# A Mamba-2 and Conformer layer on eight cores: the decay product reads the scores from PSUM, and the transposes of x move to the samples' PSUM bank

### What is the reference?

```python
xdt = xc * dtc[..., None]
seg = cum[:, :, :, None] - cum[:, :, None]
mask = jnp.tril(jnp.ones((q, q), dtype=bool))[:, :, None, None]
decay = jnp.exp(jnp.where(mask, seg, -jnp.inf))
cb = jnp.einsum('bcqgn,bckgn->bcqkg', cc, bc)
y_intra = jnp.einsum('bcqkgr,bckgrp->bcqgrp', cb[..., None] * decay, xdt)
decay_end = jnp.exp(cum[:, :, -1:] - cum)
st = jnp.einsum('bcqgn,bcqgrp->bcgrpn', bc, xdt * decay_end[..., None])
```

### What was edited?

VectorE's masked copy of the scores (cbm) is dropped: the decay product reads bank 4 directly. The scores therefore stay in bank 4 until the last product of their unit, and the transposes of x go to bank 2, among the samples' steps. One table now gives the order of all writers of bank 2; each waits for the reader of the one before. TensorE issues the transposes of x at the start of slot 7, ahead of the second half of z and of the last chunk's products; before, they stood behind these. VectorE's operation that reads them (xdt) stays in slot 7 behind its work on the last chunk.

```diff
-    cbm = sb("cbm", [128, 4, 128], F32, pb)
...
+    def bank2_table():
+        out = []
+        for n in range(-1, 32):
+            for s in range(8):
+                if n < 31 and s == 7:
+                    out.append((("ptx", n + 1, 0), dve_done, ("xdt", n + 1)))
+                if n >= 0 and (n % 4, s) in STEP_AT:
+                    g, (k, i) = n // 4, STEP_AT[n % 4, s]
+                    by, what = {"f": (act_done, ("zs_s", g)), "c": (act_done, ("xact_s", g)), "x": (dve_done, ("Bt_s", g)),
...
+                    out.append(((k, g, i), by, what))
+        return out
+
+    bank2 = bank2_table()
+    bank2_at = {key: n for n, (key, _, _) in enumerate(bank2)}
+
+    def bank2_free(*key):
+        n = bank2_at[key]
+        return (bank2[n - 1][1], bank2[n - 1][2]) if n else (dve_done, ("vt", 33))
...
             def btok(u):
                 e.wait_ge(*act_done["ev", "c", u, 2])
                 if u:
-                    e.wait_ge(*dve_done["xdt", u - 1])
+                    e.wait_ge(*dve_done["MT", 4 * u - 1])
...
             def xtok(u):
-                e.wait_ge(*dve_done["cbm", u])
+                e.wait_ge(*act_done["ev", "c", u, 1])
+                by, what = bank2_free("ptx", u, 0)
+                e.wait_ge(*by[what])
                 for c in range(4):
                     for j in range(2):
-                        ins = e.transpose(v3(psb(4), 4)[:, c, j * 128:(j + 1) * 128], xact[u % 2][:, j, c * 128:(c + 1) * 128], identb)
+                        ins = e.transpose(v3(psb(2), 4)[:, c, j * 128:(j + 1) * 128], xact[u % 2][:, j, c * 128:(c + 1) * 128], identb)
                 ins.then_inc(*pe_done.up("ptx", u))
...
             def step(g, k, i):
                 w = v3(wtile("wg", g), 8)
-                by, what = step_free(g, k, i)
+                by, what = bank2_free(k, g, i)
                 e.wait_ge(*by[what])
...
+                    if n + 1 < 32 and s == 7:
+                        xtok(n + 1)
                     if n + 1 < 32:
                         for k, j in PP_SLOTS[s]:
                             item(k, n + 1, j)
...
-                    if n + 1 < 32 and s == 7:
-                        xtok(n + 1)
                     if 0 <= n < 32 and (n % 4, s) in STEP_AT:
                         step(n // 4, *STEP_AT[n % 4, s])
...
             def mt(u, c):
                 n = 4 * u + c
                 e.wait_ge(*act_done["E", n])
-                e.wait_ge(*dve_done["cbm", u])
+                e.wait_ge(*pe_done["pcb", u])
                 if n >= 2:
                     e.wait_ge(*pe_done["py", n - 2])
-                e.tensor_tensor(out=MT[c % 2], in0=Et[c % 2], in1=cbm[:, c:c + 1, :].broadcast_to([128, 4, 128]), op=ALU.mult).then_inc(
+                e.tensor_tensor(out=MT[c % 2], in0=Et[c % 2], in1=ps[4][:, 128 * c:128 * c + 128].unsqueeze(1).broadcast_to([128, 4, 128]), op=ALU.mult).then_inc(
                     *dve_done.up("MT", n))
...
-                        if s == 6:
-                            e.wait_ge(*pe_done["pcb", n + 1])
-                            if n >= 0:
-                                e.wait_ge(*dve_done["MT", 4 * n + 3])
-                            e.tensor_tensor(out=cbm, in0=v3(ps[4], 4), in1=tri.unsqueeze(1).broadcast_to([128, 4, 128]), op=ALU.mult).then_inc(
-                                *dve_done.up("cbm", n + 1))
                         if s == 7:
                             e.wait_ge(*pe_done["ptx", n + 1])
-                            e.tensor_tensor(out=ahq(xdt[(n + 1) % 2]), in0=psb(4).rearrange("p (a h q) -> p a h q", a=4, h=4),
+                            e.tensor_tensor(out=ahq(xdt[(n + 1) % 2]), in0=psb(2).rearrange("p (a h q) -> p a h q", a=4, h=4),
                                             in1=bcall(dtv, n + 1, 64), op=ALU.mult).then_inc(*dve_done.up("xdt", n + 1))
```

More of the change, by code:

```diff
@@ L365, in build_pass @@
                (3, 2): ("ms", 0), (3, 3): ("S", 7)}
[L367 to L377, removed]
+    def bank2_table():
[7 more added lines that the diff above has]
+                    by, what = {"f": (act_done, ("zs_s", g)), "c": (act_done, ("xact_s", g)), "x": (dve_done, ("Bt_s", g)),
+                                "b2": (act_done, ("cdc", g)), "b1": (dve_done, ("cb_s", g)), "y1": (dve_done, ("yacc", g)),
+                                "Y": (dve_done, ("ya", g, i)), "S": (dve_done, ("S", g, i)), "yt": (dve_done, ("t1_s", g)),
+                                "ms": (act_done, ("rsl", g))}[k]
+                    out.append(((k, g, i), by, what))
[5 more added lines that the diff above has]
+        return (bank2[n - 1][1], bank2[n - 1][2]) if n else (dve_done, ("vt", 33))
     def bch(t, u, c, width):
```

### Where does the old version spend its time?

How to read it: one execution, slowest core, us unless ns; L and a number is a source line. 1 busy time by engine, 2 the same in 40 slices (tenths; PEclk the granted TensorE clock), 3 DMA queues, 4 the chain that set the end, 5 groups by cost and what they waited for, 6 DMA issues and landing times.

```text
span 1833.9 us, 31508 instructions; the slowest of 8 cores (1814.5 to 1833.9 us)
## 1 busy us (share of the span) xinstructions
PE 1521.5 (83%) x9624; PEld 841.1 (46%) x9784; DVE 822.9 (45%) x1539; ACT 826.8 (45%) x1836; POOL 541.2 (30%) x556
## 2 busy tenths in 40 slices
PE   4677989899798798887887878888787799999976
PEld 4644555365554354453544444444444344444432
DVE  0032233537635656565654655647666311111135
ACT  0033143234666666666666667566565211111134
POOL 2000000000024534544544545435445000122235
PEclk9976778968879999999999999989999799999988
DMA  9943142332111422415134250332403532321246
GB/s 200 248 124 81 47 99 38 85 78 41 35 36 23 112 51 70 101 42 117 33 81 93 48 120 22 90 88 45 107 16 87 170 87 41 81 35 35 41 131 225
DMA packets 121835, 151.59 MB, mean 83 GB/s; under 512 B 25774, under 2 KB 101806, under 8 KB 117290
## 3 DMA queue, kind: packets, MB, share of 16 engines
q1 hardware_dynamic: 108714, 103.52, 18.5%
q0 software_dynamic: 12960, 46.04, 15.2%
HBM read 154.90 MB, written 43.56 MB: 108 GB/s over the span
## 4 chain that ended last, share of the span: by engine, by line
PE 61%; ACT 10%; DVE 9%; issue 9%; POOL 5%; DMA 4%; DVEq 0%; SPq 0%; POOLq 0%; ACTq 0%
PE ps L571 11%; PE ps L736 9%; PE ps L442 8%; PE ps L738 6%; PE ps L567 5%; PE ps L768 3%; PE ps L406 2%; PE ps L480 2%; DMA wa<-w_ada 2%; PE ps L500 2%; PE ps L481 2%; PE ps L604 2%; DVE ynst L1258 1%; ACT xact L896 1%; POOL yg L1558 1%
## 5 line engine op out<-in xcount | busy, mean ns | idle before, releaser
L571 PE MATMUL ps<-hT,rb 128*128 128x512 bf16 x1463 | 362.1, 390 | 5.8 <-issue 1.5
L571 PEld LDWEIGHTS ps<-hT,rb 128*128 128x128 bf16 x1536 | 144.2, 100 | 157.0 <-issue 25.8
L910 ACT ACTIVATE Et<-ps,dt_all 128x128 f32<-128x128 f32 x512 | 144.3, 388 | 70.3 <-PE ps L604 56.2
L1221 DVE TENSOR_TENSOR MT<-Et,cbm 128x512 bf16<-128x512 f32 x128 | 151.2, 1183 | 43.8 <-ACT Et L910 42.5
L567 PE MATMUL ps<-xpad,Dg 128*128 128x512 bf16 x504 | 134.6, 407 | 41.3 <-ACT xact L896 37.3
L1021 ACT ACTIVATE sgc<-ps 128x512 f32<-128x512 f32 (+1 forms) x80 | 41.0, 523 | 257.8 <-PE ps L738 256.9
L442 PE MATMUL ps<-wv,hT 128*128 128x512 bf16 (+1 forms) x526 | 148.3, 448 | 2.3 <-issue 1.3
L1229 DVE TENSOR_TENSOR ytmp<-ps,dt_all 128x256 f32<-128x256 f32 x128 | 54.2, 423 | 211.2 <-PE ps L622 207.9
L1462 POOL TENSOR_TENSOR Hd<-HT,dt_all 128x256 f32<-128x256 f32 x128 | 88.4, 691 | 183.0 <-DVE HT L1233 150.3
L738 PE MATMUL ps<-hT,rb 128*128 128x512 bf16 (+1 forms) x637 | 127.4, 342 | 0.2
L736 PE MATMUL ps<-yn,rb 128*128 128x512 bf16 x498 | 113.8, 379 | 9.0 <-DVE sgc L1367 7.2
(11 more groups left out here) (238 smaller groups left out, 2863.5 us busy)
## 6 DMA issues: line engine op xcount, KB each, us to landing
h0f<-st_h SPq DMA_DIRECT2D x64, 256.0 KB, 3.6
o_hs<-h0f SPq DMA_DIRECT2D x64, 256.0 KB, 2.8
wa<-w_ada SPq DMA_DIRECT2D x12, 1024.0 KB, 11.3
rb<-w_wg POOLq DMA_DIRECT2D x8, 1536.0 KB, 12.3
xt<-xp SPq DMA_DIRECT2D x16, 512.0 KB, 8.1
h0T<-st_hT POOLq DMA_DIRECT2D x32, 256.0 KB, 4.3
ynd<-ynst SPq DMA_DIRECT2D x32, 256.0 KB, 2.2
yn<-ynd SPq DMA_DIRECT2D x4, 2048.0 KB, 20.9
```

Source lines behind the costliest of these rows:

```text
L571: ins = e.matmul(bank, lhsT=w[:, kc, c0_:c0_ + 128], rhs=hT[:, kc, blk(s)], start=(kc == 0), stop=(kc == 7))
L910: ins = e.activation(out=Et[c % 2][:, h, :], in_=ps[5 + c % 2][:, h * 128:(h + 1) * 128], func=AF.Exp, bias=ncum[:, 4 * s + c, 4 * g + h:4 ...
L1221: e.tensor_tensor(out=MT[c % 2], in0=Et[c % 2], in1=cbm[:, c:c + 1, :].broadcast_to([128, 4, 128]), op=ALU.mult).then_inc(*dve_done.up("MT ...
```

### How long did it take before?

| what | value |
| --- | --- |
| time, median of 3 | 1828.29 us (1827.09 to 1903.55) |
| profiled execution | 1835.42 us, span 1833.9 us on the slowest core |
| spans of the cores | 1814.5 to 1833.9 us |
| TensorE (PE) busy | 1521.5 us, 83% |
| VectorE (DVE) busy | 822.9 us, 45% |
| ScalarE (ACT) busy | 826.8 us, 45% |
| GpSimd (POOL) busy | 541.2 us, 30% |
| chain that ended last | PE 61%, ACT 10%, DVE 9%, issue 9%, POOL 5%, DMA 4% |
| from 890 to 990 us, in the units | PE 84.68, DVE 59.95, ACT 63.21, POOL 46.84 us busy of 100; clock 0.94 |

### What was predicted before the run?

TensorE, about 83% busy, was taken to set the end of the 32-unit stage. The terms summed as 1828 + 80 - 19 - 28 - 5 = 1856 us; the prediction was 1858 us, range 1832 to 1880.

### Did it help?

The edit cost 4.5% of the run time.

The changed kernel takes 1911.04 us (median; 1907.37 to 1913.62) against 1827.69 us before: 1.0453 times the time, 95% interval 1.0423 to 1.0483. It is slower by about 83 us. Comparisons leave out runs in which one die ran at a visibly lower clock.

The account below looks back on a forecast made before the run.

Parts of the forecast that it names:

- three terms it subtracted as gains: In the 32 units: 19 us of Bm waits absorbed, 28 us from the quicker decay product, 5 us from a better clock.
- The cost of the order: TensorE, slots 6 and 7: waits before x's transposes and for xdt, about 3.3 us a unit, 80 us over 24 units.
- What later waits absorb: TensorE's waits for Bm, 3.4 us seven times: start from the same xdt, so later TensorE absorbs about 19 us.
- What the quicker product gives back: TensorE's waits before the mean-square product, 24.9 us behind xpad and some 16 behind ytok and sq: 28 us back.
- The clock: TensorE in the units: a few us (5) may return by a better clock in the pauses.
- The sum: Whole kernel: 1828 + 80 - 19 - 28 - 5 = 1856 us; the prediction then given was 1858 us.
- The other end it named: In the units, late chains catch up and nearly all TensorE waits vanish: about 1825 us; no separate chance stated.
- The stage: The stage of the 32 units, where TensorE, about 83% busy, sets the end and VectorE is some 60% busy.

### Why was the prediction wrong?

The main cause of the 83 us is the order in which one PSUM bank was shared. The transposes of x were put ahead of the last chunk on TensorE, but VectorE still read them (xdt) behind its three operations on that chunk; so the samples' step of slot 7, next in line for the bank, held up the in-order TensorE for about 2.6 us in 24 of 32 units, and a lower clock behind these pauses made its work longer. With VectorE's read alone moved ahead of the chunk, the changed kernel took 1834.39 us instead of 1911.04, the waits for it fell from 61.8 us to nothing, and TensorE's busy time fell by 35.4 us (795.0 to 759.6, core 1). With the transposes in bank 7 in place of the samples' bank 2, and the product from PSUM, the kernel took 1789.66 us, faster than the 1827.69 of before.

The prediction had this main cause and the price of its waits right; the steps that failed are two of the three terms it subtracted as gains, 28 us for the quicker product and 5 us for the clock. Its terms, one by one:

- **The cost of the order (forecast 80 us): right.** From one unit of the trace before, 2.45 us were read for the step of slot 7, and 0.5 to 1.3 us were estimated for the transposes; the changed kernel waited 61.8 + 22.3 = 84.1 us.
- **What later waits absorb (forecast 19 us): right in kind, too small.** The wait of the samples' state step for its input from GpSimd (Bm) went from 27.1 us to none. That TensorE came later accounts for at least a part of it: with xdt made first, where TensorE does not come later, 7.3 us of this wait were left, and GpSimd's Bm had become quicker as well (1285 to 1079 ns).
- **What the quicker product gives back (forecast 28 us): the first step that failed.** The product did become quick, 1183 to 682 ns on average, but the wait that was to shrink, TensorE's wait before it sums the squares of the output (the mean-square product), went from 44.3 to 48.5 us, and stayed at 49.2 with the transposes in bank 7. The prediction counted this wait as one that a quicker decay product shortens, since it hangs on VectorE, GpSimd and ScalarE in turn; the timeline of the changed kernel (core 1) shows that the decay product is not part of that chain:

```profile
1014.59 0.61 PE L644 MATMUL ps<-KB,ytok 128*128 128x128 bf16 x8
...
1015.49 0.41 DVE L1249 TENSOR_TENSOR ytok<-ytmp,ps 128x256 bf16<-128x256 f32 x1
...
1015.82 1.40 DVE L1258 SCALAR_TENSOR_TENSOR yg<-xact,KF,ps 128x512 f32<-128x512 bf16 x2
...
1017.13 0.68 DVE L1233 TENSOR_TENSOR MT<-Et,ps 128x512 bf16<-128x512 f32 x1
1017.42 2.12 POOL L1564 TENSOR_TENSOR yg<-yg,zs 128x1024 f32<-128x1024 f32 x1 [1.09 <-DVE yg L1258]
1019.15 0.28 PE L626 MATMUL ps<-xdt,MT 128*128 128x64 bf16 x4
...
1019.70 1.15 ACT L942 ACTIVATE sq<-yg 128x512 bf16<-128x512 f32 x2 [2.24 <-PE ps L634]
...
1020.75 1.07 ACT L903 ACTIVATE xpad<-ps 128x512 bf16<-128x512 f32 x2
1021.58 0.59 PE L650 MATMUL ps<-sq,onesb 128*128 128x512 bf16 x2 [1.93 <-ACT xpad L903]
```

The chain is: TensorE's transposes of the output (L644), VectorE's yg, GpSimd's yg of 2.12 us, ScalarE's squares, and behind them in ScalarE's order the evictions of xpad, the first of which frees the bank. (The bracket of sq names TensorE's L634, whose semaphore moved last, at 1019.65; what sq needs in the code and had to wait for is GpSimd's yg, done at 1019.54.) The product (L1233) starts behind VectorE's yg and is done at 1017.81, 1.3 us before TensorE uses it at 1019.15. Making the product shorter moves nothing in the chain of this unit.
- **The clock (forecast 5 us back from the pauses): wrong in sign.** The 5 us stood on no row. TensorE's busy time in the units rose by 27.7 us for the same work. 49.5 us more of it ran at half clock (80.2 to 129.7 us); if work at half clock takes twice as long, that is an estimated 25 us of the 27.7. The mask matmuls, which come right behind the pause, have 14.9 us of the rise: the granted clock was 0.55 in the 2.8 us behind a pause of 2.43 us, and the large mask took 0.61 us instead of 0.39. With the pauses of slot 7 taken away the masks were back at 101.6 us (105.4 before, 120.3 with the pauses), and the work at half clock at 52.0. The Trainium skill, "TensorE: Matmul & The Clock Gate", section Terms, says that a monitor of the engine's busyness can gate its clock to half; the 0.55 behind a nearly empty stretch agrees with that.
- **The sum.** Forecast 80 - 19 - 28 - 5 = +28 us. Measured in the units: 84.1 - 27.1 + 4.2 (mean-square product) + 27.7 (longer busy time, chiefly the clock) - 4.8 (other waits) = +84.1 us. Two terms failed, and both had been entered as gains: each is some 32 us off, and together they are more than the 56 us by which the sum is short. The forecast of 1858 us also stands 2 us above its own sum.
- **The other end it named (about 1825 us: in the pauses the late chains catch up, and nearly all of TensorE's waits vanish): it did not come.** Beside the 84.1 us of new waits, 119.8 us of the 147.5 were left.
- **The stage was read too short.** It was taken for 700 to 1430 us; on core 1 it begins at 518. The wait for Bm was for that reason read as 23.5 us where the whole stage has 27.1 on core 1 and 27.4 on core 0, the core of the rows. The wait behind xpad, read as 24.9 us, comes to 25.6 over the whole stage of core 0; core 1, with 36.4, puts more of the same wait down to xpad. This isn't what failed.

The quicker product was not worthless. Where the bank was shared and the product still read SBUF, the kernel took 1942 us, 31 more than the change, and TensorE waited 23.3 us for the product, in 8 units. Its value on TensorE's path depends on whether VectorE is late, and in the kernel before it hardly ever is: TensorE waited 0.2 us for it there. How the gain of 41 us with the transposes in bank 7 divides between the product and the earlier xdt stays open.

### What carries over to other kernels?

When two users share a buffer, write down for each handover where the reader stands in its engine's order, not only where the writer does: an early write with a late read holds the bank for all that lies between, and an in-order engine then stops for it. An operation that became quicker gives time back only in waits that the timeline leads through it; that the same engine does both is not enough. A pause of TensorE is to be priced with what it does to the clock behind it: here that cost about 1 us for a pause of 2.6 us, and was no gain.

### What did the runs show of the hardware?

- Pauses of 2.4 to 2.8 us, in units in which TensorE is about 80% busy, were mostly followed by the lower clock: on the slowest core, of 15 such pauses that came after 3 us at a clock of 1.00, 14 were followed by a mean clock of 0.50 to 0.75 in the next 2.8 us. On core 1 the work at half clock grew by 49.5 us with the 24 pauses, by estimate 25 us of TensorE's time, about 1 us a pause. With the pauses of slot 7 gone, and those before the transposes (up to 1.3 us) still there, it was below that of the kernel before (52.0 against 80.2 us).
- VectorE's product of two SBUF inputs took 673 ns at best, 864 at the median and 7724 at most in the kernel before; with the second input in PSUM in place of SBUF, broadcast over four heads in both, 670, 684 and 690:

```profile
L1221 DVE TENSOR_TENSOR MT<-Et,cbm x128: 673/864/7724, 539.4 to 1418.8; 128x512 bf16<-128x512 f32 x128
```

```profile
L1233 DVE TENSOR_TENSOR MT<-Et,ps x128: 670/684/690, 521.9 to 1484.8; 128x512 bf16<-128x512 f32 x128
```

  The Trainium skill, "SBUF — State Buffer", section Who interferes with whom, says that a VectorE instruction with two SBUF inputs contends with GpSimd's reads and one with a single SBUF input does not. The spread agrees, and so does GpSimd's side: Bm took 1285 ns on average before and 1079 with the product from PSUM.
